# Both heads' transposed weights copied ahead of the next exponentials, and the first two heads scored ahead of V's last tile

### What is the reference?

```python
s = einsum('qe,ke->qk', q, k) * SCALE + bias     # 128 x 1024
p = softmax(s)
o = einsum('qk,ke->qe', p, v)
```

### What was edited?

Group by group, the first two heads are scored together, ahead of V's last tile; the second head's scores go to PSUM banks 4 and 5, which the transposes use too, so the first head's transposes wait until VectorE has read those scores. The scores of the second pair come behind the first head's transposes. ScalarE's order within a pair becomes: copy of the previous pair's result, the four copies of both heads' transposed weights, the two exponentials of the next pair. In group 1 two waits for GpSimd's sums of the sample's values ask for one sum fewer.

```diff
--- before.py
+++ after.py
@@ -43,6 +43,7 @@
 IN_UNITS = 4 * len(BLOCK_COLS)
 XBANK, ZBANK, OBANK, MISC = 6, 4, 2, 3
 SBANKS = (6, 0)
+FIRST_ODD = 4
 ROWS_B2 = SEQ // 16
 
 
@@ -425,7 +426,7 @@
             z_transposes(pe, g, Q_OWN)
             for x in range(CH + 3, 2 * CH + 1):
                 if x == 2 * CH:
-                    scores(pe, (g * HEADS,))
+                    scores(pe, (g * HEADS, g * HEADS + 1))
                 project(pe, g, x, SAMPLE_HALF_WAY.get(x) if g == 1 else None)
                 if g == 0 and x == CH + 3:
                     forget_transposes(pe)
@@ -798,6 +799,7 @@
                     act.activation(lf_t[3][:, :, :], lf_t[0][:, :, :], ACT.Ln, bias=1.0).then_inc(f_exp, 1)
                 if t == CH - 1:
                     weights_exp(act, g * HEADS)
+                    weights_exp(act, g * HEADS + 1)
                     if g == 0:
                         for n in range(14, 16):
                             high(act, n)
@@ -819,6 +821,10 @@
         def heads(g):
             return range(g * HEADS, (g + 1) * HEADS)
 
+        def score_bank(n):
+
+            return FIRST_ODD if n % HEADS == 1 else SBANKS[n % 2]
+
         def scores(pe, heads_of_pair):
 
             for n in heads_of_pair:
@@ -830,21 +836,22 @@
                     if g == 0:
 
                         pe.wait_ge(c_done, 1)
-                if h == 1:
+                if h == 3:
 
                     pe.wait_ge(v_kept, (g + 1) * CH)
             for c in range(2):
                 for n in heads_of_pair:
                     h = n % HEADS
                     r = slice(h % 2 * HD, (h % 2 + 1) * HD)
-                    last = nc.tensor.matmul(ps[:, SBANKS[n % 2] + c, :], QT[r, h // 2, :], KTr[r, h // 2, c * 512:(c + 1) * 512], start=True, stop=True)
+                    last = nc.tensor.matmul(ps[:, score_bank(n) + c, :], QT[r, h // 2, :], KTr[r, h // 2, c * 512:(c + 1) * 512], start=True, stop=True)
                     if c == 1:
                         last.then_inc(s_ps, 1)
 
         def weights_transposed(pe, n):
 
             pe.wait_ge(p_done, n + 1)
-
+            if n % HEADS == 0:
+                pe.wait_ge(s_added, n + 2)
             for t in range(CH):
                 if n >= 1 and t % 4 == 0:
                     pe.wait_ge(pt_kept, 2 * n - 1 + t // 4)
@@ -875,15 +882,16 @@
         def attention_pe(pe, g):
 
             n0, n1 = g * HEADS, (g + 1) * HEADS
-            scores(pe, (n0 + 1,))
             for n in range(n0, n1):
-                if n % 2 == 0 and n + 2 < n1:
+                if n % 2 == 0 and n > n0 and n + 2 < n1:
                     scores(pe, (n + 2, n + 3))
                 if g == 0 and n == n1 - 1:
 
                     reduce_sample(pe, 3)
                     project(pe, 1, 0)
                 weights_transposed(pe, n)
+                if n == n0:
+                    scores(pe, (n + 2, n + 3))
                 if n % 2 == 1 and n + 1 < n1:
                     outputs(pe, n // 2)
                 if n in SAMPLE_HEADS:
@@ -922,8 +930,8 @@
             elif n == HEADS:
                 dve.wait_ge(bias_in[0], 16 * (HEADS // 2 + 1))
             elif n == HEADS + 1:
-                dve.wait_ge(v_add, PAGES)
-            src = ps[:, SBANKS[n % 2]:SBANKS[n % 2] + 2, :].rearrange("p a b -> p (a b)")
+                dve.wait_ge(v_add, PAGES - 1)
+            src = ps[:, score_bank(n):score_bank(n) + 2, :].rearrange("p a b -> p (a b)")
             dve.tensor_tensor_reduce(S[n % 3][:, :], src, bias[n % 2 if g == 0 else 0][:, :], -SCALE, 3.0e38, ALU.add, ALU.min,
                                      smax[:, n % 3, 0:1]).then_inc(s_added, 1)
 
@@ -958,7 +966,7 @@
 
             act.wait_ge(pt_ps, 2 * n + half + 1)
             if n == HEADS and half == 0:
-                act.wait_ge(v_add, PAGES)
+                act.wait_ge(v_add, PAGES - 1)
 
             if n >= 2 and half == 0:
                 act.wait_ge(pv_ps, n // 2)
@@ -973,17 +981,18 @@
 
         def attention_act(act, g):
             n0, n1 = g * HEADS, (g + 1) * HEADS
-            weights_exp(act, n0 + 1)
-            for n in range(n0, n1 + 1):
-                if n < n1:
-                    weights_kept(act, n, 0)
-                    weights_kept(act, n, 1)
-                if n == HEADS + 4:
-                    sample_act(act, 1)
-                if n + 2 < n1:
-                    weights_exp(act, n + 2)
-                if n - 1 > n0 and n % 2 == 0:
-                    output_kept(act, g, (n - 1 - n0) // 2)
+            for n in range(n0, n1, 2):
+                if n > n0:
+                    output_kept(act, g, (n - 2 - n0) // 2)
+                for k in (n, n + 1):
+                    weights_kept(act, k, 0)
+                    weights_kept(act, k, 1)
+                    if k == HEADS + 4:
+                        sample_act(act, 1)
+                for k in (n + 2, n + 3):
+                    if k < n1:
+                        weights_exp(act, k)
+            output_kept(act, g, PAIRS - 1)
 
 
         SAMPLE_HALF_WAY = {CH + 5: ("max", 0), CH + 6: ("sum", 0)}
```

### What does the profiler show before the change?

The page is one execution under the profiler, slowest core; times in us unless marked ns, Lnnn a source line. Parts: engine busy times, 40 slices in busy tenths (PEclk is TensorE's granted clock), DMA queues, the critical chain, the costliest instruction groups (busy, mean ns, idle before and its releaser), DMA issues.

```text
span 643.1 us, 9905 instructions; the slowest of 8 cores (636.9 to 643.1 us)
## 1 busy us (share of the span) xinstructions
PE 589.4 (92%) x4172; PEld 522.8 (81%) x4172; DVE 242.3 (38%) x478; ACT 170.7 (27%) x330; POOL 111.5 (17%) x82
## 2 busy tenths in 40 slices
PE   2887897997899998997779999999999999999997
PEld 1675675774587876674579999999999999999997
DVE  3668863704607669576511121110013221111000
ACT  5665614316613252124331100000024020000000
POOL 2002452002445075454050000000000000000000
PEclk9998998999999998998899999999999999999999
DMA  8774312423507041607908699999987788888840
GB/s 234 231 232 127 99 51 66 131 69 108 171 3 214 1 148 55 167 8 194 323 24 258 197 287 314 297 348 353 328 293 258 268 271 286 288 297 293 253 106 18
DMA packets 39659, 123.32 MB, mean 192 GB/s; under 512 B 7840, under 2 KB 9000, under 8 KB 39614
## 3 DMA queue, kind: packets, MB, share of 16 engines
q1 hardware_dynamic: 37042, 116.77, 57.1%
q0 software_dynamic: 1536, 4.23, 2.5%
q10 hardware_dynamic: 1036, 1.68, 0.8%
HBM read 121.04 MB, written 1.63 MB: 191 GB/s over the span
## 4 chain that ended last, share of the span: by engine, by line
PE 75%; DVE 10%; ACT 6%; DMA 4%; issue 3%; POOL 1%; SPq 1%; POOLq 0%; ACTq 0%; DVEq 0%
PE ps L1253 46%; PE ps L370 6%; PE ps L372 6%; PE ps L371 6%; PE ps L840 3%; DVE acc L490 2%; DMA x_rows<-in_x_keys 2%; ACT Xh L696 2%; PE ps L871 2%; DVE Xl L472 2%; DMA raw<-in_w_in 1%; DVE zss L524 1%; PE ps L851 1%; ACT PT L965 1%; PE ps L1272 1%
## 5 line engine op out<-in xcount | busy, mean ns | idle before, releaser
L1253 PE MATMUL ps<-XS,slot 128*128 128x129 f32 x1792 | 202.1, 275 | 0.0
L1253 PEld LDWEIGHTS ps<-XS,slot 128*128 128x128 f32 x1792 | 201.0, 192 | 0.0
L370 PE MATMUL ps<-Wh,Xh 128*128 128x512 f32 x272 | 114.7, 422 | 24.8 <-DVE Wl L302 12.1
L371 PE MATMUL ps<-Wl,Xh 128*128 128x512 f32 x272 | 109.6, 403 | 0.0
L372 PE MATMUL ps<-Wh,Xl 128*128 128x512 f32 x272 | 109.5, 403 | 0.0
L370 PEld LDWEIGHTS ps<-Wh,Xh 128*128 128x128 f32 x272 | 53.4, 196 | 41.3 <-issue 23.9
L1253 PE MATMUL ps<-HS,slot 128*128 128x129 f32 x704 | 79.1, 275 | 0.0
L1253 PEld LDWEIGHTS ps<-HS,slot 128*128 128x128 f32 x704 | 78.9, 192 | 0.0
L302 POOL TENSOR_TENSOR Wl<-raw,Wh 128x1024 fp32r<-128x1024 f32 x19 | 46.5, 2464 | 112.7 <-ACT Wh L297 112.6
L372 PEld LDWEIGHTS ps<-Wh,Xl 128*128 128x128 f32 x272 | 53.2, 196 | 11.9
L371 PEld LDWEIGHTS ps<-Wl,Xh 128*128 128x128 f32 x272 | 53.4, 196 | 11.4 <-issue 1.2
(11 more groups left out here) (211 smaller groups left out, 508.6 us busy)
## 6 DMA issues: line engine op xcount, KB each, us to landing
slot<-in_w_layers SPq DMA_DIRECT2D x164, 512.0 KB, 5.9
raw<-in_w_in SPq DMA_DIRECT2D x24, 512.0 KB, 4.8
xt_raw<-in_x_keys_t SPq DMA_DIRECT2D x8, 512.0 KB, 6.2
x_rows<-in_x_keys SPq DMA_DIRECT2D x8, 512.0 KB, 6.7
bias<-c_dram SPq DMA_DIRECT2D x8, 512.0 KB, 3.9
xT<-in_x_own_t SPq DMA_DIRECT2D x1, 516.0 KB, 4.5
out_k_prompt<-zt ACTq DMA_DIRECT2D x2, 256.0 KB, 2.5
out_v_prompt<-V ACTq DMA_DIRECT2D x2, 256.0 KB, 4.1
```

The costliest lines, as they stand in the source:

```text
L370: nc.tensor.matmul(out, xh, h, start=k == 0, stop=False)
L371: nc.tensor.matmul(out, xh, l, start=False, stop=False)
L1253: last = nc.tensor.matmul(ps[:, bank + f, 0:TOK], slot[m % SLOTS][:, col:col + P], x[:, kt, :], start=kt == 0, stop=kt == g["last_kt"])
```

### What were the times without the change?

| | us |
|---|---|
| median of 3 runs | 649.73 (647.13 to 655.31) |
| profiled execution, its own time | 644.88 |
| its span, slowest core | 643.1 |
| spans of the eight cores | 636.9 to 643.1 |
| TensorE busy in that span | 589.4 (92%) |
| VectorE busy | 242.3 (38%) |
| ScalarE busy | 170.7 (27%) |
| GpSimd busy | 111.5 (17%) |

### Did it help?

Change in run time: -1.6%.

The changed kernel took 636.8 us by the median of 10 runs (633.43 to 641.47), against 647.3 us of the kernel before in the same sessions. The ratio is 0.9842, with a 95% interval of 0.9812 to 0.9873: 1.6% faster, 10.5 us by the medians.

A forecast was written before the change was run, and what follows sets the result against it. Both stretches of heads were taken as bound by a chain passing between the engines, not one engine. Group 0's 6.5 us (4.8 plus 2.4 less 0.7) and group 1's some 4 made 10.5 of 649.7: 639.2 us, range 634 to 646.

The forecast's parts named there:

- Group 0 starts 4.8 us sooner: Group 0, chain behind V's last tile: first product with V at about 156 instead of 160.75 us, 4.8 us saved.
- two heads' scores cost what one head's cost: Group 0's early scores: a pair's scores take 1.99 us against 2.00 for one head, so scoring two early costs nothing.
- One exponential leaves the chain of each pair: Group 0, each pair's chain: one exponential of 1.24 us leaves it, 2.4 us saved over two pairs.
- The last pair takes back 0.7 us in group 0: Group 0, last pair: its exponential now comes later and takes back about 0.7 us of the gain.
- In group 1 the early start gains nothing at first: Group 1, second pair: normalised no earlier, as VectorE's in-order reductions wait for GpSimd and the keys, ending at 305.77 us.
- GpSimd's last chain starts some 4 us sooner: Group 1's end: the chain from 322.36 us, which gates the layers, should start some 4 us earlier through the new order.
- The way to a slower time that was named: Group 1: late GpSimd sums hold up VectorE and ScalarE; with group 0's gain lost, 653 us; over 2% slower 0.03.

### Why was the prediction right, and which of its steps missed?

The forecast was 639.2 us, 10.5 us off 649.7. Measured were 636.8 us, against 647.3 us of the kernel before in the same sessions: 10.5 us, ratio 0.9842. **The main cause is two gains of about the same size that add up: the second head's scores and bias no longer stand behind V's last tile, and a pair's copies no longer wait behind an exponential.** Scoring two heads ahead of V's last tile alone gave 0.6% (641.8 for 645.6 us), ScalarE's copies ahead of the exponentials alone gave 0.9% (639.8 for 645.6 us), each by two executions. By the steps that the two edits touch, as means over eight cores, they gave 4.2 and 4.5 us, and both together 11.2: the rest is partly TensorE's clock, as told below.

- *Group 0 starts 4.8 us sooner, since the second head's scores and bias leave the chain behind V's last tile.* Right in size: 4.95 us in a core whose clock was high before (17.25 to 12.30 us from the first scores to the first pair's product with V). The median over the cores is 5.75, as four cores had run part of that stretch at 1.2 GHz before and none did after. The cause is not the early scores alone, though: at the upper clock they alone gave 3.6 us (17.25 to 13.64), and ScalarE's new order alone 0.7 (to 16.56), since one exponential stands ahead of the first pair's copies too. The basis, that two heads' scores cost what one head's cost, held: 1.99 us for eight instructions in pairs, 1.98 for four. The Trainium skill, "TensorEngine Tiling (Array Packing)", Theoretical Speedup, gives up to twofold for a contraction of 64 or less; by these rows the trace agrees.
- *One exponential leaves the chain of each pair, 2.4 us over two pairs.* Right in kind, too large in size: 1.73 us (7.52 to 6.66 us a pair). The exponential (1.24 us) and 0.27 us of issue time went, but both heads' transposes now follow each other closely and wait for the copies that empty the banks.
- *The last pair takes back 0.7 us in group 0.* Too small, 1.2 us, and a cause was missing: with the pairs closer together the last head's bias load (5.73 us) is not there in time, and a normalisation stands behind that head's addition in VectorE's order. The load took as long before (5.2 to 7.8 us over the eight cores, against 4.2 to 6.3), and GpSimd, which masks that bias, waited for it then too, but in seven of eight cores TensorE did not wait for the normalisation behind it; in the eighth, whose load took 7.8 us, the step was 16.24 us long. In the changed kernel TensorE waits 0.8 to 1.8 us for it in all eight. With the last pair's exponential alone put back early the step came down by 0.7 us only, and the two cores with the shortest loads (4.8 and 5.3 us) were back at 15.6.
- *In group 1 the early start gains nothing at first, as VectorE waits for GpSimd and the keys.* Borne out in direction: with the early scores alone the sample's columns, which the layers wait for, stayed where they were (46.47 for 46.35 us behind group 1's first scores). On top of the new order they bring 1.5 us at the second pair and 0.4 us at the columns. With VectorE's wait for GpSimd and the keys taken away (the sample's scores of group 1 are then left out) the second pair came another 1.1 us and the columns 1.9 us sooner; the low clock and VectorE's own work are the rest of what holds that pair.
- *GpSimd's last chain starts some 4 us sooner and with it the layers.* This step missed. The chain started 5.9 us sooner by the median (37.2 to 31.3 us behind the first scores), yet the columns only 3.6 us (46.35 to 42.79), since something else ends last: TensorE's last product. The forecast counted the late exponentials of the last pair in group 0 and forgot them in group 1, where the last pair grew from 4.74 to 7.32 us. With ScalarE's old order ahead of the last pair alone it was 4.74 again and GpSimd's chain ended last again. The changed kernel's timeline of group 1's end (start, length, engine, line, operation, [idle before, releaser]) shows a part of those 2.6 us, VectorE's normalisation (L919), 2.56 us long instead of 0.75, beside GpSimd's operations:

```profile
313.57 3.04 POOL L1170 TENSOR_TENSOR vB<-vB,sB 128x512 f32<-128x512 f32 x3 [13.36 <-DVE sB L1163]
...
316.57 1.49 POOL L1170 TENSOR_TENSOR v_own_b<-v_own_b,sB 1x512 f32<-1x512 f32 x1
...
317.27 2.56 DVE L919 TENSOR_SCALAR S<-S,smax 128x1024 f32<-128x1024 f32 x1
...
318.02 1.25 POOL L1082 TENSOR_TENSOR acc_b<-vB 128x512 f32<-128x512 f32 x1
```

- *The layers' length was taken as fixed.* It shrank by 1.3 us by the median: six of eight cores run their start at 2.4 GHz, but for 0.7 us at most, where all eight had spent 3.4 us of it at 1.2 GHz. Why is open. TensorE no longer stands idle for 1.7 us ahead of the columns, and in the three kernels that had that wait (the kernel before, the one with the early scores alone and the one with the old order ahead of the last pair) all 24 cores had a low stretch of 3.4 us or more there. But the missing wait is not enough: with ScalarE's new order alone TensorE did not wait either, and seven of eight cores kept the low stretch (311.69 us behind the columns, as before).
- *The sum.* This, and the larger gain of clock in group 0, made up for what the mis-sized and missed steps cost. That 10.5 us were forecast and 10.5 measured is luck in part; the term for the layers and the one for the clock were not in the sum.

The way to a slower time that was named, VectorE and ScalarE held up by late sums of GpSimd, did not come about: the second head's addition in group 1 had stood idle for 0.19 us on those sums.

### What carries over to other kernels?

Before work is moved off a chain, ask for each stretch which wait ends last there once it is gone: here one early start paid 3.6 us alone, and 5 with the copies moved too, in a stretch without other waits, and next to nothing in one where an in-order engine waits for a load. When work is only put later (two exponentials behind four copies), the last round has nothing to hide it: count that term once in each loop. Read the granted clock at the start of a long stage as well: it was worth 1.2 to 1.7 us in six of eight cores here, and whether a core gets it did not follow from TensorE's last wait alone. And look at what lies ahead of the first changed step: the two kernels with one half of the change each reached it 0.9 and 1.5 us earlier by the mean of their cores, with the same work ahead of it, which is no gain of theirs.

### What did the runs show of the hardware?

- VectorE's normalisation of 128x1024 float32 values in place took 0.75 us alone, 1.28 us where a GpSimd operation was running as it began (it ended 0.55 us behind that operation) and 2.56 us where two of them (from 316.57 and 318.02 us) ended after it had begun. Where the running operation ended 0.10 us behind its start it kept its 0.75 us, and GpSimd's next one, begun in its course, took 1.59 us against 1.05 (324.76 and 324.82 us in the kernel before). The Trainium skill, "SBUF — State Buffer", SBUF: two separate sides, calls the port pair that VectorE and GpSimd share an exclusive lock, held for a whole instruction. The trace agrees: the 2.56 us end 0.56 us behind the end of the second GpSimd operation.
- The low clock at the layers' start cost a little less than half its length: with 3.4 to 3.9 us of it behind the columns a core took 311.4 to 311.9 us to the end, with 6.8 us 313.0 to 313.1, with none 309.9 to 310.1, and with 0.6 to 0.7 us 310.3 to 310.4.
- The load of the last head's bias of group 0 to all partitions (512 KB) took 5.2 to 7.8 us over the eight cores before and 4.2 to 6.3 in the changed kernel, where the median of such loads on the slowest core was 3.9 and 4.9 us. Two loads of weights of the same size are issued 0.4 us behind it. That they slow it was not tested.
